# Ten preloaded expert_u tiles, 1104 dense columns of expert_v, and a finish block by block

### What is the reference?

```python
def peer_ffn(h, w_q, sub_keys_1, sub_keys_2, expert_u, expert_v):
    q = (h @ w_q).reshape(B, S, PEER_HEADS, 2, PEER_HALF)
    s1 = jnp.einsum('bshd,hnd->bshn', q[..., 0, :], sub_keys_1)
    s2 = jnp.einsum('bshd,hnd->bshn', q[..., 1, :], sub_keys_2)
    ...
    # top 16 of each, top 16 of their 256 sums: expert numbers eidx, gate = softmax
    def block(args):                       # 2 blocks of 128 tokens, KT = 8 heads x 16
        h_t, idx, g = args
        u = jnp.take(expert_u, idx, axis=0)
        act = jax.nn.gelu(jnp.einsum('td,tkd->tk', h_t, u), approximate=False)
        vv = jnp.take(expert_v, idx, axis=0)
        return jnp.einsum('tk,tkd->td', g * act, vv)

def hybrid_layer(...):
    ...
    x = x + gate1 * rms_norm(mix, post_mix_w)
    h = rms_norm(x, pre_ffn_w) * (1.0 + scale2) + shift2
    ff = peer_ffn(h, w_q, sub_keys_1, sub_keys_2, expert_u, expert_v)
    return x + gate2 * rms_norm(ff, post_ffn_w)
```

### What does the change do?

Ten of the 128 expert_u tiles (numbers 24, 30, ..., 78) get buffers of their own and are loaded ahead of the later query tiles. Six of the dot products of gathered rows move from the picking stage to ahead of it (198 instead of 192 are done by then). The dense columns of expert_v go from 1024 to 1104, taken as three matmuls of 368 columns in three banks instead of two of 512, and the gathered columns from 1024 to 944, in seven slots instead of six. The last four expert_v tiles are multiplied for block 0 first and then for block 1; ScalarE and VectorE finish block 0 and then block 1. x is read back in four pieces instead of one, and the gate rows are made in two halves.

The diff, without its context lines, assertions and declarations of semaphores:

```diff
 ...
+        kept_at = [junk_at + GU + n * KU * P for n in range(2)] + [acc_at + n * KU * P for n in range(6)] + [q_at + KC * T + n * KU * P for n in range(2)]
+        kept_tile = [view(a, KU, P) for a in kept_at]
 ...
-        v_row = [view(row_at + (n + UROWS - 1) % UROWS * GV, GV) for n in range(UROWS)]
+        v_row = [view(row_at + (n + UROWS - 1) % VROWS * GV, GV) for n in range(VROWS)]
 ...
+        fa = Steps(sem("act_final"), " ".join(f"total{b} sums{b} mean{b} ln{b} exp{b}" for b in range(TB)))
 ...
-            return ps[:, b * 5 * GROUP:b * 5 * GROUP + VD]
+            return ps[:, b * 4 * GROUP:(b * 4 + 3) * GROUP].rearrange("p (a c) -> p a c", a=3)[:, :, 0:VG]
+        def in_groups(v):
+            return v.rearrange("p (a c) -> p a c", a=3)
+        def product_slot(j):
+            if j in KEPT:
+                return kept_tile[KEPT.index(j)], kept_land[KEPT.index(j)], 1
+            i = j - sum(k < j for k in KEPT)
+            return u_tile[i % len(u_tile)], tile_land[i % len(u_tile)], i // len(u_tile) + 1
 ...
-                sp.dma_start(u_tile[j % len(u_tile)].rearrange("p a b -> p (a b)"), u_dense[j]).then_inc(tile_land[j % len(u_tile)], 16)
+                dst, landed, _ = product_slot(j)
+                sp.dma_start(dst.rearrange("p a b -> p (a b)"), u_dense[j]).then_inc(landed, 16)
 ...
+            sp.wait_ge(a2.sem, a2.at("exp1"))
+            for n in (0, 1, 8, 9):
+                product_tile(KEPT[n])
+            sp.wait_ge(mod_sum, 7)
+            for n in (2, 3):
+                product_tile(KEPT[n])
+            sp.wait_ge(v2.sem, v2.at("xn11"))
+            sp.wait_ge(stored, 16)
+            for n in range(4, 8):
+                product_tile(KEPT[n])
-            for j in range(4, NKEYS):
-                sp.wait_ge(tile_ps, j - 3)
-                product_tile(j)
+            loaded = [j for j in range(NKEYS) if j not in KEPT]
+            for n, j in enumerate(loaded):
+                if n >= len(u_tile):
+                    sp.wait_ge(tile_ps, loaded[n - len(u_tile)] + 1)
+                    product_tile(j)
-                sp.dma_start(v_tile[j % len(u_tile)], v_dense[j - NKEYS]).then_inc(tile_land[j % len(u_tile)], 16)
-                if j - 4 == NKEYS + (TB + 1) * D // P:
-                    sp.wait_ge(stored, 16)
-                    sp.dma_start(xf[:, :, :], rows_of(out)).then_inc(x_in, 16)
+                sp.dma_start(v_tile[j % len(v_tile)], v_dense[j - NKEYS]).then_inc(v_tile_land[j % len(v_tile)], 16)
+                piece, at = divmod(j - 4 - NKEYS - (TB + 1) * D // P, 8)
+                if at == 0 and 0 <= piece < 2 * TB:
+                    if piece == 0:
+                        sp.wait_ge(stored, 16)
+                    b, c = piece // 2, slice(piece % 2 * D // 2, (piece % 2 + 1) * D // 2)
+                    sp.dma_start(xf[:, b, c], out[b * P:(b + 1) * P, c]).then_inc(x_in, 16)
 ...
-                if n < UROWS:
-                    pool.wait_ge(u_dot, min(last_use(UROWS - 1) + n, TB * KTOP))
+                if n < len(v_row):
+                    pool.wait_ge(u_dot, min(last_use(UROWS - 2) + n, TB * KTOP))
-                if 0 < n < len(v_row):
-                    for q in range(P // 4 + 6 * (n - 1), P // 4 + 6 * n if n < len(v_row) - 1 else T // 4):
+                if 0 < n < UROWS:
+                    for q in range(P // 4 + 6 * (n - 1), P // 4 + 6 * n if n < UROWS - 1 else T // 4):
 ...
-            def square(src, col, w):
-                nc.scalar.activation(squares[:, 0:w], src, ACT.Square, accum_out=ss[:, col:col + 1]).then_inc(fin_a, 1)
-            def norm(b, n):
-                act.wait_ge(fin_a, n)
-                nc.scalar.activation(ss[:, 14 + b:15 + b], ss[:, 8 + b:9 + b], ACT.Identity, bias=ss[:, 12 + b:13 + b]).then_inc(fin_a, 1)
-                act.wait_ge(fin_a, 4 * (b + 1))
-                nc.scalar.activation(lns[:, 12 + b:13 + b], ss[:, 14 + b:15 + b], ACT.Ln, bias=cst[:, 0:1], scale=1.0 / D).then_inc(fin_a, 1)
-                act.wait_ge(fin_a, 4 * (b + 1) + 1)
-                nc.scalar.activation(rstd[:, 12 + b:13 + b], lns[:, 12 + b:13 + b], ACT.Exp, scale=-0.5).then_inc(fin_a, 1)
+            def square(src, col, to, name):
+                fa.done(nc.scalar.activation(to, src, ACT.Square, accum_out=ss[:, col:col + 1]), name)
+            def norm(b):
+                act.wait_ge(fa.sem, fa.at(f"sums{b}"))
+                fa.done(nc.scalar.activation(ss[:, 14 + b:15 + b], ss[:, 8 + b:9 + b], ACT.Identity, bias=ss[:, 12 + b:13 + b]), f"mean{b}")
+                act.wait_ge(fa.sem, fa.at(f"mean{b}"))
+                fa.done(nc.scalar.activation(lns[:, 12 + b:13 + b], ss[:, 14 + b:15 + b], ACT.Ln, bias=cst[:, 0:1], scale=1.0 / D), f"ln{b}")
+                act.wait_ge(fa.sem, fa.at(f"ln{b}"))
+                fa.done(nc.scalar.activation(rstd[:, 12 + b:13 + b], lns[:, 12 + b:13 + b], ACT.Exp, scale=-0.5), f"exp{b}")
 ...
-            act.wait_ge(gw2_ps, 1)
-            nc.scalar.activation(gw2[:, 0:3 * GROUP], ps[:, 2 * GROUP:5 * GROUP], ACT.Copy).then_inc(gw2_out, 1)
-            nc.scalar.activation(gw2[:, 3 * GROUP:], bank(7), ACT.Copy).then_inc(gw2_out, 1)
+            for g in range(4):
+                act.wait_ge(gw2_ps, g // 2 + 1)
+                nc.scalar.activation(gw2[:, g * GROUP:(g + 1) * GROUP], bank(3 + 4 * (g % 2)), ACT.Copy).then_inc(gw2_out, 1)
-            act.wait_ge(v_sum, KTOP)
-            square(total[0], 12, GV)
-            act.wait_ge(fin_a, 1)
-            act.wait_ge(tile_ps, 2 * NKEYS)
-            square(sums(0), 8, VD)
-            act.wait_ge(fin_a, 2)
-            act.wait_ge(gated, 2)
-            square(sums(1), 9, VD)
-            norm(0, 2)
-            act.wait_ge(v_sum, TB * KTOP)
-            square(total[1], 13, GV)
-            norm(1, 7)
+            for b in range(TB):
+                act.wait_ge(v_sum, (b + 1) * KTOP)
+                square(total[b], 12 + b, squares[:, 0:GV], f"total{b}")
+                act.wait_ge(sums_ps, b + 1)
+                act.wait_ge(fa.sem, fa.at(f"total{b}"))
+                square(sums(b), 8 + b, in_groups(squares[:, 0:VD]), f"sums{b}")
+                norm(b)
 ...
-            def rows(col, banks):
-                for k in range(KC):
-                    last = mm(bank(banks[k // 4], k % 4 * P, k % 4 * P + P), col[:, k:k + 1].broadcast_to([P, P]), ident, start=True, stop=True)
+            def rows(col, banks, first=0):
+                for k in range(4 * len(banks)):
+                    last = mm(bank(banks[k // 4], k % 4 * P, k % 4 * P + P), col[:, first + k:first + k + 1].broadcast_to([P, P]), ident, start=True, stop=True)
 ...
-                pe.wait_ge(tile_land[j % len(u_tile)], 16 * (j // len(u_tile) + 1))
+                w, landed, count = product_slot(j)
+                pe.wait_ge(landed, 16 * count)
-                    last = mm(bank(5 + j % 2, 0, T), u_tile[j % len(u_tile)][:, k, :], h2T[:, k, :], start=(k == 0), stop=(k == KU - 1))
+                    last = mm(bank(5 + j % 2, 0, T), w[:, k, :], h2T[:, k, :], start=(k == 0), stop=(k == KU - 1))
 ...
-            for j in range(NKEYS):
-                s = (NKEYS + j) % len(u_tile)
-                pe.wait_ge(tile_land[s], 16 * ((NKEYS + j) // len(u_tile) + 1))
-                w = v_tile[s]
-                for b in range(TB):
-                    for lo, hi in ((0, GROUP), (GROUP, VD)):
-                        last = mm(sums(b)[:, lo:hi], dense[:, b, j // 2, :, j % 2], w[:, lo:hi], start=(j == 0), stop=(j == NKEYS - 1))
-                last.then_inc(tile_ps, 1)
-                if j == D // P - 1:
-                    rows(gcol[:, 1, :], (2, 3, 4, 7)).then_inc(gw2_ps, 1)
+            def dense_sums(j, b):
+                w = v_tile[j % len(v_tile)]
+                for g in range(3):
+                    last = mm(sums(b)[:, g, :], dense[:, b, j // 2, :, j % 2], w[:, g * VG:(g + 1) * VG], start=(j == 0), stop=(j == NKEYS - 1))
+                return last
+            def landed(j):
+                pe.wait_ge(v_tile_land[j % len(v_tile)], 16 * (j // len(v_tile) + 1))
+            ends = NKEYS - len(v_tile)
+            for j in range(ends):
+                landed(j)
+                dense_sums(j, 0)
+                dense_sums(j, 1).then_inc(tile_ps, 1)
+                if j in (D // P - 1, 2 * D // P - 1):
+                    half = j // (D // P)
+                    if half:
+                        pe.wait_ge(gw2_out, 2)
+                    rows(gcol[:, 1, :], (3, 7), half * KC // 2).then_inc(gw2_ps, 1)
+            for b in range(TB):
+                for j in range(ends, NKEYS):
+                    if b == 0:
+                        landed(j)
+                    last = dense_sums(j, b)
+                last.then_inc(sums_ps, 1)
 ...
-                dve.wait_ge(tile_ps, 2 * NKEYS)
-                tt(ff[b][:, 0:VD], sums(b), gw2[:, 0:VD], ALU.mult).then_inc(gated, 1)
+                dve.wait_ge(fa.sem, fa.at(f"sums{b}"))
```

(46 more changed lines are left out.)

### What did one profiled run look like?

One profiled execution on the slowest core, in us unless ns is written; L12 is line 12 of the kernel. 1 busy time (PEld: TensorE's weight loads), 2 busy tenths in 40 slices (PEclk: granted clock), 3 DMA queues, 4 the chain that ended last, 5 costly groups with the idle time before them and its releaser, 6 DMA issues.

```text
span 1966.0 us, 26998 instructions
## 1 busy us (share of the span) xinstructions
PE 1811.8 (92%) x10225; PEld 1328.9 (68%) x10225; DVE 1339.8 (68%) x2611; ACT 390.3 (20%) x840; POOL 726.1 (37%) x789
## 2 busy tenths in 40 slices
PE   3799999999998999999999999879899999999980
PEld 3687787777874468888888888768874444444430
DVE  6855666656664033598888875899986665566678
ACT  3022222222221020011111111687630000000000
POOL 2002222122121000465434344338884544544455
PEclk8799999999999999999999999999999999999995
DMA  9947655766556651999999999886449999999997
GB/s 395 420 182 279 251 197 223 272 261 246 198 217 271 232 220 53 367 332 409 409 409 409 408 407 409 298 253 206 139 162 409 409 410 409 409 409 409 409 387 300
DMA packets 140456, 614.23 MB, mean 312 GB/s; under 512 B 15536, under 2 KB 15664, under 8 KB 117040
## 3 DMA queue, kind: packets, MB, share of 16 engines
q1 hardware_dynamic: 66192, 325.09, 42.5%
q0 software_dynamic: 73728, 285.25, 38.4%
q10 hardware_dynamic: 416, 2.25, 0.3%
HBM read 608.33 MB, written 4.19 MB: 312 GB/s over the span
## 4 chain that ended last, share of the span: by engine, by line
PE 58%; DMA 23%; DVE 11%; POOL 4%; issue 3%; ACT 1%; DVEq 0%; SPq 0%; ACTq 0%
PE ps L1284 20%; DMA arena<-in_v_rows,arena 19%; PE ps L960 14%; PE ps L1008 6%; PE ps L1194 6%; POOL arena L560 3%; PE ps L1045 3%; PE ps L1339 3%; DVE arena L1793 2%; DVE arena L1412 2%; DVE ps L1732 2%; DVE arena L1724 2%; DMA arena<-in_ada 2%; DMA arena<-in_w_in 1%; PE ps L1310 1%
## 5 line engine op out<-in xcount | busy, mean ns | idle before, releaser
L1369 PE MATMUL ps<-arena 128*128 128x512 f32 x1024 | 443.2, 595 | 4.5 <-DMA arena<-in_v_dense 3.8
L1793 DVE SCALAR_TENSOR_TENSOR arena<-arena 128x1024 f32<-128x1024 f32 x254 | 326.3, 1285 | 170.7 <-DMA arena<-in_v_rows,arena 166.4
L560 POOL DMA_INDIRECT arena<-in_u_rows,arena x256 | 261.2, 1020 | 351.0 <-DVE arena L1724 290.8
L1284 PE MATMUL ps<-arena 128*128 128x256 f32 x1792 | 386.9, 379 | 0.0
L1284 PEld LDWEIGHTS ps<-arena 128*128 128x128 f32 x1792 | 340.4, 190 | 46.2
L1369 PEld LDWEIGHTS ps<-arena 128*128 128x128 f32 x1024 | 201.9, 197 | 244.4 <-issue 238.9
L960 PE MATMUL ps<-arena 128*128 128x256 f32 x1440 | 350.1, 386 | 1.6 <-DMA arena<-in_w_in 1.6
L560 POOL DMA_INDIRECT arena<-in_v_rows,arena x256 | 262.8, 1026 | 237.9 <-DVE arena L1793 213.1
L1724 DVE SCALAR_TENSOR_TENSOR arena<-arena,ps 128x1152 f32<-128x1152 f32 x208 | 279.0, 1349 | 62.0 <-DMA arena<-in_u_rows,arena 61.4
L960 PEld LDWEIGHTS ps<-arena 128*128 128x128 f32 x1440 | 261.0, 190 | 39.9 <-DMA arena<-in_w_in 3.2
L1391 DVE SCALAR_TENSOR_TENSOR arena<-arena 128x2048 f32<-128x2048 f32 x60 | 143.6, 2393 | 3.6 <-DMA arena<-in_ada 3.6
(11 more groups left out here) (252 smaller groups left out, 1765.1 us busy)
## 6 DMA issues: line engine op xcount, KB each, us to landing
arena<-in_ada SPq DMA_DIRECT2D x96, 1024.0 KB, 7.1
arena<-in_v_dense SPq DMA_DIRECT2D x128, 512.0 KB, 6.8
arena<-in_u_dense SPq DMA_DIRECT2D x128, 448.0 KB, 6.8
arena<-in_w_in SPq DMA_DIRECT2D x45, 1024.0 KB, 7.3
arena<-in_w_tail SPq DMA_DIRECT2D x32, 1024.0 KB, 8.4
arena<-in_w_in SPq DMA_DIRECT2D x12, 512.0 KB, 16.7
arena<-in_u_rows,arena POOLq DMA_INDIRECT x256, 11.1
arena<-in_v_rows,arena POOLq DMA_INDIRECT x256, 10.4
```

The costliest lines, as they stand in the source:

```text
L560: nc.gpsimd.indirect_dma_start(out=row, out_offset=None, in_=table[:, :], in_offset=bass.IndirectOffsetOnAxis(ap=i32(idx[:, b, k:k + 1]), ...
L1284: last = mm(bank(5 + j % 2, 0, T), u_tile[j % len(u_tile)][:, k, :], h2T[:, k, :], start=(k == 0), stop=(k == KU - 1))
L1369: last = mm(sums(b)[:, lo:hi], dense[:, b, j // 2, :, j % 2], w[:, lo:hi], start=(j == 0), stop=(j == NKEYS - 1))
L1793: stt(total[b], row, w, total[b], ALU.mult, ALU.add).then_inc(v_sum, 1)
```

### What were the times without the change?

| | |
|---|---|
| median of 3 runs | 1966.23 us (1965.63 to 1967.06) |
| profiled execution: its own time, its span | 1967.69 us, 1966.0 us |
| PE busy | 1811.8 us (92%) |
| DVE busy | 1339.8 us (68%) |
| POOL busy | 726.1 us (37%) |
| ACT busy | 390.3 us (20%) |
| DMA moved | 614.23 MB, mean 312 GB/s |

### Did it help?

The kernel now needs 1.1% less time.

| | before | after |
|---|---|---|
| median | 1966.34 us | 1944.88 us (1944.44 to 1945.27, 4 runs) |
| ratio, 95% interval | | 0.9894 [0.9882, 0.9905] |
| profiled execution: its own time, its span | 1967.69, 1966.0 us | 1944.77, 1943.0 us |
| PE busy | 92% | 95% |
| DMA moved | 614.23 MB | 609.06 MB |

Two rows of the page after, part 5, answer to the earlier trace rows; the last number before the arrow is idle time ahead of the group.

What follows compares the result with a forecast made beforehand. Prediction: TensorE and 409 GB/s transfers bound expert_v; picking 8 us shorter, TensorE 36 us longer, dense sums ending near 1935 us, rows near 1930 us; either finish gives 1943 to 1947 us, forecast 1946 us, range 1938 to 1956 us.

Steps and rivals of the forecast that it cites:

- What bounds the stage: expert_v stage, kernel before: TensorE without gaps and DMA at 409 GB/s both bind; dense sums end at 1907.5 us, then only rows.
- More TensorE work: expert_v dense sums: 1536 records of 368 columns make 479 us, 36 us more, ending near 1935 us.
- Fewer bytes: expert_v transfers: 5.2 MB less, 13 us at 409 GB/s, ending the gathered rows near 1930 us.
- Six dot products out of picking: Picking stage, VectorE busy 104.9 of 110 us: six dot products of about 1.43 us leave, shortening it by 8 us.
- Room for six rows by the preload: Before picking: ten preloaded tiles take 4.6 MB out of the full stretch, room for 7.8 rows of 590 KB.
- the case in which the six save nothing: Picking stage: if the six moved dot products save nothing, the kernel takes 1954 us.
- The finish: After the last product: block 1's square and norm 2 us, last two operations 2.4 us, store 3.4 us.
- The strongest way to a slower kernel: expert_v stage: seven row slots take bandwidth from dense tiles; 0.25 us wait at each of 128 tiles gives about 1978 us.

### Why was the prediction right?

The forecast was 1946 us and the time 1944.88 us. The main cause of the 21.5 us is the new split of expert_v. It gives TensorE work for the 43 us in which, before, only gathered rows were moved: with 1024 dense columns put back and all else as changed, the kernel took 1962.4 us, 17.5 us more. In the traces of those two kernels the old split ends with the rows, at 1948.3 us and 11.8 us of finish, and the new one with TensorE, at 1934.7 us and 8.3 us of finish, which is 17.1 us apart.

- **What bounds the stage.** The prediction said that in the kernel before TensorE and the transfers both bind in the expert_v stage, and that the rows end last. The trace shows it: TensorE with 4.5 us of gaps and 409 GB/s until 1907.5 us, then rows alone at 359 GB/s, the last of them added by 1956.6 us. The Trainium skill (DMA: Bandwidth & Descriptors, Where 436 GB/s comes from) puts the ceiling of the ports at 435 GB/s and the share of the memory for one of the two cores on a stack at about 358 GB/s, and says that for transfers from HBM the memory side binds. The measured 409 GB/s lies below the first and above the second; here the measurement decides.
- **More TensorE work.** Predicted: 1536 records of 368 columns in 479 us, the dense sums from 1448 to 1935 us. Measured: 477.3 us, 1447.8 to 1934.7 us. The Trainium skill (TensorE: Matmul & The Clock Gate, Back-to-back issue gap) gives N/2.4 + 2.5 ns as the gap of an isolated matmul at the higher clock, and about 131 ns for N = 512 in a stream of weight loads and matmuls. As an estimate from the first, and on the assumption of two such passes for each record, it would be 311.7 ns at 368 columns and 431.7 ns at 512. The trace has 477.3 us / 1536 = 310.7 ns and 443.2 us / 1024 = 432.8 ns, which agrees with that estimate; that a record is two passes is not shown by itself.
- **Fewer bytes.** Predicted: 5.2 MB less is 13 us at 409 GB/s, and the rows end near 1930 us. This term was too small. The rows ended at 1925.7 us, and with the old split at 1948.3 us, so the split moved them by 22.6 us and not by 13. The prediction priced the 5.2 MB at the rate of both streams and left out that the rest of the last stretch would speed up too. With the old split put back the last 52 us ran at 352 GB/s, 18.3 MB; at 409 GB/s these take 44.8 us, so some 7 us more come from there (an estimate), and 20 of the 22.6 us are accounted for. In the kernel before that stretch ran at 359 GB/s, and its chain went through GpSimd, which issued a gather every 1.39 us with no wait for a slot (74.6% of the chain from 1900 to 1947 us), while VectorE was busy for 37.8 of 42.5 us. The forecast for the rows still came within 5 us by luck: it also started from the last add but two (1950.4 us) and not from the end of the last (1956.6 us), an error of 6 us the other way. Neither error reached the total, since TensorE had become the later of the two, by 9.0 us where the prediction had them end nearly together.
- **Six dot products out of picking.** Predicted: 8 us, from six times 1.43 us in a stage that VectorE binds. Measured: picking went from 216.8 to 208.7 us. Without the preload and with the six put back it took 218.0 us, and the kernel 6.9 us more. Of two kernels without the preload, the one that had the six done earlier went from its first pick to its first dense sum in 202.7 us, and the other in 212.3 us.
- **Room for six rows by the preload.** Predicted: 4.6 MB less in a full stretch is room for 7.8 rows. Measured: between 740 and 760 us, ahead of the expert_u stage, the transfers went from 34 to 274 GB/s, and the last dot product ahead of picking ended at 1237.0 us instead of 1240.8 us although six more had been done. With the six moved and nothing preloaded, the rows came late, the first pick started 10.1 us later than in the changed kernel and the kernel took 1954.0 us, as the prediction had for the case in which the six save nothing.
- **The finish.** Predicted: some 8 us behind the last product, from square and norm (2 us), two scaling operations (2.4 us) and the store (3.4 us). Measured: 8.3 us. The sum had no term for the gating, which took 1.3 us; the norm cost nothing of its own, as it ran beside it. The total is so small only because block 0 is finished while TensorE works on block 1; with the last four tiles in order the kernel took 2.3 us more (3.5 us in the trace). When the rows are last, the new finish is longer than the old: 11.8 us from the last add to the end of the span, with 1024 columns, where the kernel before had 9.4 us, since it gated both dense sums ahead of its last two adds.
- **The strongest way to a slower kernel.** In the prediction it was that a seventh slot takes bandwidth from the dense tiles. TensorE waited 7.0 us in that stage instead of 4.5, not 32 us more, and with six slots instead of seven the time was the same (1945.07 against 1944.88 us).

One rule fits the changed kernel and its variants: the span ends 8.3 us after the dense sums or 11.8 us after the last gathered row, whichever is later. The 8.3 us are read from the changed kernel and the 11.8 us from the one with 1024 columns. The variants with six slots, without the preload, without the preload and the move, and with 1080 columns then end within 0.2 us of it; the one with the last tiles in order has its own 12.1 us behind the dense sums. At 1104 columns TensorE is later by 9 us, at 1080 columns (in six slots) the rows are later by 4 us, and the medians differ by 1.7 us, no more than single executions of one kernel do. The parts are not additive: 17.5 us for the split, 6.9 us for the preload and the move and 2.3 us for the order of the last tiles are more than the 21.5 us measured. What stays open is the preload without the move, which was not tried. The read of x in four pieces and the gate rows in two halves stood in every run, so what they do alone is not shown.

### What carries over to other kernels?

When two engines share a stage and one of them stops early, shift work until both end together. The stretch in which one of them worked alone is worth more than the bytes that the shift saves: what is left of it then also moves at the rate of the full stage. Moving an operation forward out of a stage whose time it adds to pays only if its data come in time: here it needed bytes taken out of the full stretch and put into a time in which the transfers had nothing to do. Order the last tiles so that one block's finish stands beside the other's products, and count how much of the finish stands behind each of the streams that may be last.

### What did the hardware show?

Transfers reached 409 GB/s with dense tiles and gathered rows in flight together, and 352 to 359 GB/s with the rows alone, in slots of 512 KB. The lower figure is not shown to be a limit of the transfers: in that stretch GpSimd issued a gather every 1.39 us without a wait for a slot, and VectorE waited 2.7 us in all between 1907 and 1951 us. GpSimd's spans for a gather of expert_v grew from 1026 to 1329 ns on average although the rows became smaller (1014 ns with 1024 columns put back, 1187 to 1258 ns in the other five runs); this was off the path, such spans are rough, and its cause was not looked for. The mean granted clock rose from 0.968 to 0.983. Before, it was 0.50, the level of 1.2 GHz, from 1920 to 1945 us, after TensorE had stopped at 1907.5 us; after, with TensorE at work until 1934.7 us, it was 1.00 from 1900 to 1920 us and 0.86 on average from there to the end.
